# Reading the old sample states with the states moving instead of standing, in a hybrid decoder step

**Profiler page.** How to read it: one execution, slowest core, us unless ns; L and a number is a source line. 1 busy time by engine, 2 the same in 40 slices (tenths; PEclk the granted TensorE clock), 3 DMA queues, 4 the chain that set the end, 5 groups by cost and what they waited for, 6 DMA issues and landing times. The chain is left out here.

```text
span 1113.5 us, 13179 instructions
## 1 busy us (share of the span) xinstructions
PE 975.8 (88%) x5077; PEld 786.4 (71%) x5077; DVE 753.9 (68%) x1020; ACT 510.1 (46%) x706; POOL 240.1 (22%) x261
## 2 busy tenths in 40 slices
PE   4499999999999799999998724899999899999764
PEld 2298979899999667665554424688888778888521
DVE  3450129988999925445542349699999689999547
ACT  4451241132121633432322103588888688888524
POOL 0000000000000000000000003366667756666320
PEclk9699999999999986989989856899999989999877
DMA  7953711112110720111114193599999979997585
GB/s 275 379 204 114 281 39 38 39 3 73 39 38 1 245 62 19 60 57 58 57 57 136 66 270 151 215 374 390 363 404 372 376 298 385 399 367 281 204 337 208
DMA packets 65491, 215.37 MB, mean 193 GB/s; under 512 B 14304, under 2 KB 35440, under 8 KB 47230
## 3 DMA queue, kind: packets, MB, share of 16 engines
q1 hardware_dynamic: 54622, 197.52, 47.9%
q0 software_dynamic: 10800, 16.93, 4.2%
HBM read 202.81 MB, written 34.49 MB: 213 GB/s over the span
## 5 line engine op out<-in xcount | busy, mean ns | idle before, releaser
L1344 DVE TENSOR_TENSOR elo<-eraw,ehi 128x1024 fp32r<-128x1024 f32 x148 | 174.2, 1220 | 0.0
L1962 DVE SCALAR_TENSOR_TENSOR z<-z,wdT 128x1024 f32<-128x1024 f32 x120 | 144.7, 1279 | 0.0
L1253 ACT ACTIVATE ehi<-eraw 128x1024 fp32r<-128x1024 f32 x148 | 144.6, 1068 | 0.0
L2053 PE MATMUL ps<-hhi,whi 128*128 128x344 f32 x576 | 124.2, 324 | 6.2 <-ACT hhi L1823 3.2
L2053 PE MATMUL ps<-hhi,wlo 128*128 128x344 f32 x576 | 123.5, 323 | 0.0
L2053 PE MATMUL ps<-hlo,whi 128*128 128x344 f32 x576 | 122.8, 322 | 0.0
L1804 ACT ACTIVATE z<-ps 128x1032 f32<-128x1032 f32 x24 | 24.8, 1035 | 212.7 <-PE ps L2053 203.5
L2053 PEld LDWEIGHTS ps<-hhi,whi 128*128 128x128 f32 x576 | 98.1, 191 | 9.0 <-issue 6.0
L1180 POOL IOTA ioti<- 128x128 int32 x1 | 0.2, 240 | 482.8 <-DVE marks L1330 482.8
L2053 PEld LDWEIGHTS ps<-hhi,wlo 128*128 128x128 f32 x576 | 98.6, 191 | 0.0
L2053 PEld LDWEIGHTS ps<-hlo,whi 128*128 128x128 f32 x576 | 97.0, 190 | 0.2 <-DVE hlo L1933 0.2
(11 more groups left out here) (393 smaller groups left out, 1699.6 us busy)
## 6 DMA issues: line engine op xcount, KB each, us to landing
eraw<-in_w_gate SPq DMA_DIRECT2D x37, 1024.0 KB, 7.7
eraw<-in_w_up SPq DMA_DIRECT2D x37, 1024.0 KB, 13.1
draw<-in_w_down SPq DMA_DIRECT2D x36, 1024.0 KB, 12.8
wada<-in_w_ada SPq DMA_DIRECT2D x24, 1024.0 KB, 9.6
wraw<-in_w_in SPq DMA_DIRECT2D x12, 1024.0 KB, 5.4
y<-expert_results SPq DMA_DIRECT2D x8, 1024.0 KB, 8.2
xt<-in_x_prompt SPq DMA_DIRECT2D x8, 512.0 KB, 5.8
wout<-in_w_out SPq DMA_DIRECT2D x1, 4096.0 KB, 15.6
```

Source lines behind the costliest of these rows:

```text
L1253: act.activation(ehi[:, b, :, k, :], eraw[:, wb(e), :, k, :], ACT.Copy).then_inc(sem("ehi_ready"), 1)
L1344: dve.tensor_tensor(elo[:, wb(e), :, k, :], eraw[:, wb(e), :, k, :], ehi[:, b, :, k, :].bitcast(F32), ALU.subtract)\
L1962: dve.scalar_tensor_tensor(out=z[:, GB0 + b, PAD:SC], in0=z[:, U0 + b, w:w + T], scalar=wdT[:, b, w:w + 1], in1=z[:, GB0 + b, PAD:SC], op0 ...
L2053: mm = pe.matmul(ps[0:n, bank + c, 0:TW], w(k), h[:, k, c * TW:(c + 1) * TW], start=first, stop=last)
```

**Timings so far.**

| what | value |
|---|---|
| time, median of 3 runs | 1107.31 us (1101.33 to 1107.74) |
| profiled execution: time, span | 1115.27 us, 1113.5 us |
| PE busy | 975.8 us (88%) |
| DVE, ACT busy | 753.9 us (68%), 510.1 us (46%) |
| mean granted PE clock | 0.922 |
| chain that ended last, by engine | PE 32%, DVE 6%, DMA 5% |

**Computes.**

```python
def step(carry, xs):
    C, n, m = carry
    ...
    num = jnp.einsum('bhts,bhse->bhte', s, vc) + a_inter[..., None] * jnp.einsum('bhtd,bhde->bhte', qc, C)
    den = jnp.sum(s, -1) + a_inter * jnp.einsum('bhtd,bhd->bht', qc, n)
    h = num / jnp.maximum(jnp.abs(den), jnp.exp(-m_t))[..., None]
    ...
    C_new = decay[..., None, None] * C + jnp.einsum('bhs,bhsd,bhse->bhde', wl, kc, vc)
```

**Change tried.** The 32 products of a state with a query used the state as weights (128x128) and the query as one moving column. Now the queries of a head (8 columns) are the weights, a state is what moves (128 columns), and the four heads write four groups of 32 output rows. This computes every query with every sample's state; ACT copies the 128x1024 result to SBUF (into the place of the third broadcast), and 8 products with columns of the identity pick the rows that belong together and turn them. The head transposes and the convolution's tails of chunk 1 go between the two steps, and the third broadcast moves from chunk 1 to chunk 2.

```diff
 ACT, sample_stage, c == 1
                     act.activation(vtok[:, :], ps[0:S, 1, :], ACT.Copy).then_inc(step("vtok_ready"), 1)
+                    act.wait_ge(step("qcol_ps"), after("qcol_ps"))
+                    act.activation(bcv[:, 2, :], ps[:, 0:2, :].rearrange("p a n -> p (a n)"), ACT.Copy)\
+                       .then_inc(step("qcol_ready"), 1)
                     conv_tails()
 ACT, chunk loop
-                if c == 1:
+                if c == 2:
+                    act.wait_ge(step("qc_ps"), after("qc_ps"))
                     broadcast(0, 2, bcv[:, 2, :])
 PE
+            def sample_states():
+
+                pe.wait_ge(step("snew_ready"), after("snew_ready"))
+                pe.wait_ge(step("vtok_ready"), after("vtok_ready"))
+                pe.wait_ge(sem("c0_in"), 64)
+                for b in range(S):
+                    for h in range(H):
+                        mm = pe.matmul(ps[32 * h:32 * h + S, b // 4, (b % 4) * DH:(b % 4 + 1) * DH], z[:, Q0 + h, SC:ZW],
+                                       c0(b, h), start=True, stop=True, skip_group_check=True)
+                mm.then_inc(step("qcol_ps"), 1)
+
             def sample_stage(c):
 
                 pe.wait_ge(sem("n2_ready"), 4 * (c + 1))
                 if c == 1:
-                    pe.wait_ge(step("snew_ready"), after("snew_ready"))
-                    pe.wait_ge(step("vtok_ready"), after("vtok_ready"))
+                    pe.wait_ge(step("qcol_ready"), after("qcol_ready"))
                     pe.matmul(ps[:, 0, 256:320], ones[:, :], sm[:, 0:2, :].rearrange("p f n -> p (f n)"), start=True, stop=True)
-                    pe.wait_ge(sem("c0_in"), 64)
                     for b in range(S):
-                        for h in range(H):
-                            mm = pe.matmul(ps[:, 1, 64 + h * S + b:65 + h * S + b], c0(b, h),
-                                           z[:, Q0 + h, SC + b:SC + b + 1], start=True, stop=True)
+                        mm = pe.matmul(ps[:, 1, 64 + b:64 + S * H:S], bcv[:, 2, b * DH:(b + 1) * DH], ident[:, b:P:32],
+                                       start=True, stop=True)
                     mm.then_inc(step("qc_ps"), 1)
@@ chunk loop
                 if c == 1:
...
-                    pe.wait_ge(sem("feat_ready"), 1)
+                if c == 2:
+                    pe.wait_ge(sem("feat_ready"), 2)
                     broadcast(0, 2)
...
-                if c == 1:
+                if c == 2:
                     pe.wait_ge(sem("bcv_ready"), 3)
...
                 if c == 1:
                     sample_tokens(c)
                     out_proj(0, H, KD)
+                    sample_states()
+                    heads_transpose(1)
+                    conv_tails()
                     sample_stage(c)
...
-                heads_transpose(c)
-                if c == 1:
-                    conv_tails()
+                if c >= 2:
+                    heads_transpose(c)
```

More of the change, by code:

```diff
@@ L67 @@
     "PE": (
-        "c9T_ps vT_ps gates_ps rowsT_ps mean_ps cT_ps sumsq_ps n0T_ps vtok_ps qc_ps tails_ps nnew_ps "
+        "c9T_ps vT_ps gates_ps rowsT_ps mean_ps cT_ps sumsq_ps n0T_ps vtok_ps qcol_ps tails_ps qc_ps nnew_ps "
         "smean_ps cmean_ps svar_ps csq_ps rank_ps"),
@@ L74 @@
     "ACT": (
-        "csilu softplus_ready srow_ready crstd_ready vtok_ready nnew_ready srstd_ready csq_ready "
+        "csilu softplus_ready srow_ready crstd_ready vtok_ready qcol_ready nnew_ready srstd_ready csq_ready "
         "csrstd_ready conv_done_s "
```

**Predicted.** TensorE was taken to set the pace in the second prompt chunk. Savings of 5.3 us to the third chunk, 2.0 from the broadcast and 4 from the clock, less 3 for its return, made 8 us: 1099 us, range 1092 to 1106.

**Outcome.** The kernel now needs 0.69% less time.

| what | before | after |
|---|---|---|
| time, median of 20 runs | 1107.72 us (1101.33 to 1111.38) | 1099.49 us (1094.27 to 1105.61) |
| ratio after to before | | 0.9931, 95% interval 0.9916 to 0.9946 |
| profiled execution: time, span | 1115.27, 1113.5 us | 1097.28, 1095.5 us |
| PE busy | 975.8 us | 957.8 us |
| mean granted PE clock | 0.922 | 0.938 |

The kernel is 0.69% faster by the ratio, 7.6 us of 1107.72; the two medians differ by 8.2 us. The two profiled executions differ by 18 us. A single profile shows where the time went; how much is read from the medians and the ratio.

What follows compares the result with a forecast made beforehand.

Steps and rivals of the forecast that it cites:

- The states' products: Second prompt chunk: 64 instructions with eight weight columns and 128 moving columns take 4.5 us instead of 11.51.
- Copy and second step: After the products: ScalarE copy 1.02 us, 16 row-picking instructions 2.0 us; stretch to the third chunk 10.1 instead of 15.4 us.
- The broadcast: Third broadcast: leaving chunk one saves 2.0 us; in chunk two it costs 3, its copy holding up VectorE's residual tile.
- If the clock stays high: After the products: some 4 us of the following nine at clock 0.50 come back, ScalarE and VectorE pieces not shrinking.
- The sum, 8 us: Whole kernel: all savings less the broadcast's cost give 8 us saved, since what follows waits for it serially.
- The forecast's other side: Products: four groups run serially at low clock, 13.5 us, with copy, second step and broadcast on top; about 1114 us.

**Why the prediction was right, and which terms were off.**

The prediction was 1099 us, the measurement is 1099.49 us. The direction and the total were right. That the total came so near is partly luck: the products saved more than forecast, and chunk 2 gave back nothing.

The main cause of the gain is TensorE's granted clock. In the kernel before, the 64 instructions of the products with the old states moved one column each, and under them the clock went from 1.00 to 0.50, where it stayed for some 13 us more. Each took 0.105 us at clock 1.00 and 0.206 us at 0.50. With 128 copies of the column moving instead of one, and nothing else changed but the order, each took 0.107 us, and the clock stayed at 1.00: 7.36 instead of 11.51 us for all 64. That alone brought the kernel to 1100.81 us, a ratio of 0.9953 (0.9929 to 0.9977); reordering the products without widening them gave 1.0004 (0.9975 to 1.0033).

From the first of these products to chunk 2's first products the profiles show 15.4 us before, 7.36 + 2.52 = 9.9 us with the widened columns and 7.5 us after. So in these profiles 15.4 - 9.9 = 5.5 of the 7.9 us saved in this stretch are the clock. The other 9.9 - 7.5 = 2.4 us are, at the same clock, the rest of the change: the moving states with their copy and second step, and the transposes and the convolution's tails put between. The clock's share depends on when the clock falls. In two other profiles of the one-column form, with only the order changed and with only the broadcast moved, the same stretch took 14.9 and 12.6 us, so that the clock's share would be 5.0 and 2.7 us.

Point by point:

- **The states' products, taken as 4.5 us between 1.8 by columns and 7.1 by instructions.** They took 1.93 us, next to the bound by columns: the four groups of eight weight columns do run side by side. Against the old form with 128 moving columns, at the same clock, the 64 instructions are 7.36 / 1.93 = 3.8 times as fast. The Trainium skill, "TensorEngine Tiling (Array Packing)", section "Theoretical Speedup", gives up to 4 times for a dimension of at most 32; the trace agrees with its 3.8.
- **Copy and second step, 1.0 and 2.0 us, with hand-overs and VectorE's chain 10.1 us in all against 15.4.** Copy and second step were right (1.02 and 1.90 us). The whole came to 7.5 us, since the products were 2.6 us shorter. The saving was 7.9 us instead of 5.3. One reading of before was incomplete: chunk 2 was taken to wait for VectorE's chain alone. In the kernel before, the chain was done at 425.05 us, and chunk 2 waited until 426.76 for ScalarE's copy of the convolution's tails. The change puts the tails earlier (copied by 412.45 us), so that after it the chain is what ends the wait.
- **The broadcast, 2.0 us saved in chunk 1 and 3 us paid in chunk 2.** The runs give no clean price in chunk 2, since the clock differs between them. With the broadcast put back into chunk 1, chunk 2's stretch was 12.30 - 10.54 = 1.8 us shorter, at a mean clock of 0.59 against 0.72. The nearest pair with chunk 2 at clock 1.00 throughout is the changed kernel with its gap filled, which has the broadcast there, and the widened old form, which has not: 9.77 - 7.52 = 2.25 us. Moving the broadcast alone gave a ratio of 0.9995 (0.9961 to 1.0030), no difference that can be resolved.
- **"If the clock stays high, some 4 us of the following nine at 0.50 come back."** This is the step that failed: the condition did not hold. The clock stayed high under the products, then fell in chunk 2 (mean 0.72), and its stretch up to the output projection went from 11.7 to 12.3 us, where the forecast had 3 - 4 = -1 us. The size was fair where the condition holds: in the widened old form, without a broadcast in chunk 2, that stretch took 7.5 us, 4.2 us less than before. What had been overlooked is that the wait ahead of chunk 2 grows. TensorE now finishes its part early and idles 2.15 us until VectorE's sample chain is done, where it idled 1.20 us before, and the clock falls behind that. With two products of 512 columns in that gap, their results unused, the clock held at 1.00 and the stretch took 9.8 us. Whether the idle time itself or the 16 instructions of four columns ahead of it brought the clock down was not tested.
- **The sum, 8 us.** The first product with the states starts at 407.95 instead of 411.49 us, 3.5 us earlier. Of these, 1.1 us were there ahead of the first place that the change touches (the first exponentials of chunk 1 start at 392.45 instead of 393.56 us), so the broadcast's leaving chunk 1 is worth about 2.4 us. With 7.9 us from the products and less 0.6 us in chunk 2 the profiles show 9.7 us; the ratio gives 7.6 us and the medians differ by 8.2 us. The profile of before lies at the long end: from chunk 1's first exponentials to chunk 2's output projection it took 45.0 us, against 41.7 and 40.1 us in the other two profiles of the one-column form. After, it is 35.3 us.

The forecast's other side, four groups running one after another at the low clock (13.5 us, 1114 us in all), did not happen: 1.93 us at clock 1.00.

What stays open is how much of the total each part carries. The change without the broadcast's move gave 0.9957 (0.9936 to 0.9978), the old form with widened columns 0.9953, the whole change 0.9931 (0.9916 to 0.9946), and the intervals overlap. So it is not shown that the moving states are worth more to the whole kernel than the widened columns: in the profiles the widened form took 33.7 us from chunk 1's first exponentials to chunk 2's output projection, 1.6 us less than the change. In the profiles the later chunks also ran shorter after than before, with the mean clock up from 0.94 to 0.96 over 200 us; as the time when the clock falls differs from one execution to another, one look at each does not show whether the change caused it.

**What to carry to other kernels.**

When a stretch in which TensorE is busy throughout shows a low granted clock, look at how little each of its products moves. Here, letting the large operand move and the small one stand took the stretch from 15.4 to 7.5 us, and merely moving copies of the same column took it to 9.9 us. Try the second first: it is a small edit, and it tells what the clock alone is worth. Price such a change over what follows too, since the low clock outlasts the products, and check whether the faster engine then idles into a new fall. Four column groups with eight weight columns each could here be priced by columns rather than by instructions (1.93 us measured, 1.8 by columns).

**What the runs showed of the hardware that I had not expected.**

A product with more columns can take less time. The same 64 weight loads and products took 11.51, 11.07 and 8.73 us in three traces with one moving column each, at mean clocks of 0.61, 0.63 and 0.82, and 7.36 us at 1.00 with 128 columns each. At clock 1.00 both forms take the same for one instruction, 0.105 and 0.107 us: the 127 further columns cost next to nothing, and the clock is the difference.

The clock fell although the profile shows no idle time of the engine: in the stretch of the products before, PE is busy for 11.60 of 11.60 us, yet the clock went from its 2.4 GHz level, at which the output projection ahead of them ran, to its 1.2 GHz level. The Trainium skill, "TensorE: Matmul & The Clock Gate", section "HAM oscillation — how this bites in real kernels", ties the fall to waits in which the engine idles. The gap ahead of chunk 2 in the changed kernel fits that in kind, 2.15 us idle and then a mean clock of 0.72, though it is shorter than the waits which that section describes; the fall under the one-column products does not fit it, and there the measurement decides.
